# A decoder-layer kernel on eight cores: rotary keys in four column groups inside the far loop, and the samples' cross attention with queries and probabilities as the stationary operand

## The chip, the cores and the metric

The kernel runs one program on the 8 cores of one Trainium2 chip. The cores don't exchange data; each reads its own inputs from memory and writes its own outputs. The metric is the device time in microseconds of the slowest core. Differences within 2% are about what a measurement of this kernel can tell from no change.

## What is computed

One layer of a decoder is applied to a prompt of 1024 tokens and to 8 samples of 8 tokens each. Cut to what matters here:

```python
def token_mixer(h, pos, past_c, past_pe, conv_buf, p):
    q_a, c_raw, pe_raw, glu_a, glu_b = split(h @ p['w_in'])      # 384, 256, 32, 512, 512 columns
    q = (rms_norm(q_a, g_q_a) @ w_q_b)                           # 8 heads of 64 + 32
    q_nope, q_pe = q[..., :64], rope(q[..., 64:], pos)
    c_new, pe_new = rms_norm(c_raw, g_kv_a), rope(pe_raw, pos)   # the latent, the one rotary key
    # attention over c and pe (samples: 2048 past tokens from pages as well), causal
    u = glu_a * sigmoid(glu_b)
    cv = silu(layer_norm(causal_dwconv(u, conv_buf, w_dw, b_dw)))   # 31 taps
    return concat(attn, cv) @ w_out

def rope(x, pos):                       # x1, x2: the two halves of 32 features
    return concatenate([x1 * cos - x2 * sin, x2 * cos + x1 * sin])

def cross_attend(h, mem_k, mem_v, p):   # 4 heads of 256, 256 memory tokens
    s = einsum('bshd,bnhd->bhsn', h @ w_xq, mem_k) * X_SCALE
    return einsum('bhsn,bnhd->bshd', softmax(s), mem_v) @ w_xo

x = x + rms_norm(mixer(rms_norm(x)));  x = x + rms_norm(cross_attend(rms_norm(x)))
x = x + rms_norm(conv_glu_ffn(rms_norm(x)))
```

The prompt's memory keys and values are computed from mem_prompt in the kernel; each sample has cached ones of its own.

## The kernel before

Each core owns 128 prompt tokens and one sample of 8 tokens. Activations lie with features on the 128 partitions and tokens along the free dimension. `h` holds NEAR = 168 columns (32 of history, 128 own, 8 of the sample), and MAIN = 138 of them go through most products (QUERIES = 130 of the prompt, 8 of the sample). The other 864 prompt tokens (`far`) are needed for their latent and their rotary key alone. ALL = 1032 = FAR + NEAR. Everything is float32. Each product in the source is two MATMUL instructions in the trace and two weight loads, but one or more rows' worth in the list of instructions; the trace's counts are therefore twice those of the code.

The order of the work on each engine is written out by hand, one instruction stream for each engine, joined by semaphores. PSUM has 8 banks: `fill(name, bank)` makes TensorE wait until the last content of the bank was read, `full(name)` is raised when it is written, `free(name)` when it was read. The weights come as units of 512 KB through a ring of 7 slots, issued by SyncE's queue, which waits until a slot's last unit was used.

The stages in time, by the trace:

- up to 40.9 us: the gated projections, query latents, and the near part of the key latents.
- the far loop, 40.9 to 72.0 us: for each of 8 k tiles, 4 products of 432 columns (`latent_unit`) into four banks; behind k = 1 the queries (`queries_in`), behind k = 5 `q_latent`, behind k = 6 `mem_total` (the memory tokens' sum of squares over features). ScalarE squares and scales each `far` tile, VectorE adds the squares to `x_sum`.
- 72.0 to 88.5 us: TensorE computes `far_total` (each far token's sum of squares), then the rotary key from unit 13 (PE_UNIT), whose last 64 columns hold its 32 features straight and with the halves exchanged: `rotary_far` on two column groups of 64, and `key2_near` on 64 columns. Between them stand `groups_total` (the latents' sum of squares, on four column groups of 32) and `spread_groups`. Then `past_scores` for the sample's 2048 gathered tokens (`lat_t`). VectorE evicts the latents (`key_in`), takes reciprocals, scales `c`, rotates the key.
- 88.5 to 125 us: keys of two head pairs (`expand_keys`, L499), the first head's scores (L601), values (L582) and the sample's attention over its past (L532 to L566, L655). VectorE runs the convolution's 31 taps (L1272) between its other duties.
- 125 to 187.6 us: the loop over heads, each with its scores, its column maximum (`find_top` on VectorE, `turn_top` and `spread_top` on TensorE), one unit of the memory's keys or values (`memory`, split in a high and a low part: `split_hi` on ScalarE, `split_lo` mostly on GpSimd at L265) and half a pair's attention. `cv_total` at head 3 and `cv_var` at head 6 are sums over the convolution's channels, of tiles that VectorE added up first (L1469 and L1471, L1481 and L1484).
- 187.6 to 224.8 us: the output projection, the query projection of the cross attention.
- 224.8 to 253.2 us: cross attention. L755 is the scores, for the prompt with `mem_k` stationary and for the sample with `xk_s` stationary and 8 columns moving; L765 and L772 turn and spread the maximum; L785 is the product with the values, likewise; L793 the denominators. Between them stand four `memory` units.
- then the projection `xa`, the feed-forward network and the end.

VectorE reaches L1144 through a helper for every reciprocal; a reader has to go by the tile's name.

## Time and profile before

| | us |
|---|---|
| timed, three executions | 408.13, 409.04, 472.42 (median 409.04) |
| the profiled execution, its own time | 405.35 |
| its span, slowest core (core 5) | 403.5 |
| spans of the 8 cores | 401.0 to 403.5 |
| granted TensorE clock, mean over the cores' spans | 0.985 to 0.996 |

The span runs from the first to the last instruction of a core. A profiled execution's own time is 1.85 us more than its span. Busy time is the sum of an engine's instructions; where several overlap, the start-to-start distance tells more than the mean duration of one.

### The profile page before, as it was taken

To read this page: it belongs to the slowest core of one execution; us is meant where nothing else is said; L and a number is where in the kernel's file an instruction comes from. 1 tells how busy PE (TensorE), PEld (TensorE's weight loads), DVE (VectorE), ACT (ScalarE), POOL (GpSimd) and SP (SyncE) were. 2 spreads that over 40 slices of the span, in tenths; PEclk is the share of its full clock that TensorE was granted. 3 is DMA by queue.
4 is the path that set the end of the run, shared out by engine and by line. 5 is a ranking of instruction groups with operands and counts; after the bars stand their busy time and mean duration, and the time that the engine had idled before them with its cause. 6 is when DMAs were issued, how large, how long until landed. Compare 5 with 4: busy or idle time off the path is not lost.

```text
span 403.5 us, 7455 instructions; the slowest of 8 cores (401.0 to 403.5 us)
## 1 busy us (share of the span) xinstructions
PE 387.3 (96%) x2959; PEld 344.5 (85%) x2959; DVE 229.6 (57%) x523; ACT 146.2 (36%) x302; POOL 87.1 (22%) x90
## 2 busy tenths in 40 slices
PE   5999999999899999989999999999999999999992
PEld 4999766465459797979999999999999999999992
DVE  1236879998999785668173365225776555510004
ACT  2314755418654666647632241341211110101120
POOL 1300079700222585663202000112000000000002
PEclk9799999999999999999999999999999999999998
DMA  7999993288101811211799811486788899966971
GB/s 183 326 257 288 327 319 140 88 261 276 50 15 42 119 67 54 106 54 59 260 295 369 312 65 54 130 281 211 254 282 279 281 279 288 276 240 195 305 230 55
DMA packets 26708, 80.43 MB, mean 199 GB/s; under 512 B 5873, under 2 KB 8273, under 8 KB 26161
## 3 DMA queue, kind: packets, MB, share of 16 engines
q1 hardware_dynamic: 25762, 75.49, 59.1%
q0 software_dynamic: 912, 4.46, 3.6%
q8 instruction: 24, 0.39, 0.4%
q14 instruction: 10, 0.08, 0.1%
HBM read 78.79 MB, written 1.14 MB: 198 GB/s over the span
## 4 chain that ended last, share of the span: by engine, by line
PE 81%; DVE 12%; issue 2%; ACT 2%; DMA 2%; POOL 1%; SPq 1%; DVEq 0%
PE ps L288 35%; PE ps L836 10%; PE ps L331 7%; PE ps L488 6%; DVE cv L1272 4%; PE ps L499 3%; PE ps L472 3%; PE ps L601 2%; DVE top L1384 2%; PE ps L755 2%; PE ps L785 2%; DMA near<-in_near_t 2%; PE ps L633 2%; PE ps L355 1%; PE ps L547 1%
## 5 line engine op out<-in xcount | busy, mean ns | idle before, releaser
L288 PE MATMUL ps<-h,ring 128*128 128x138 f32 (+2 forms) x976 | 120.0, 285 | 0.1
L288 PEld LDWEIGHTS ps<-h,ring 128*128 128x128 f32 x976 | 118.8, 191 | 1.0 <-DMA ring<-in_units 0.3
L1272 DVE SCALAR_TENSOR_TENSOR cv<-u,vecs,cv 128x168 f32<-128x168 f32 x120 | 43.7, 434 | 0.0
L836 PE MATMUL ps<-hid,ring 128*128 128x136 f32 x352 | 40.9, 279 | 0.0
L836 PEld LDWEIGHTS ps<-hid,ring 128*128 128x128 f32 x352 | 40.8, 190 | 0.0
L1144 DVE RECIPROCAL inv_root<-root 128x138 f32<-128x138 f32 (+1 forms) x4 | 4.1, 1014 | 57.5 <-ACT root L847 57.5
L1130 ACT ACTIVATE act_g<-fconv 128x128 f32<-128x128 f32 (+1 forms) x44 | 9.0, 251 | 62.3 <-DVE fconv L1615 62.3
L1706 POOL TENSOR_TENSOR sq<-sq 128x138 f32<-128x138 f32 (+1 forms) x18 | 9.1, 507 | 98.2 <-ACT sq L1065 98.2
L1659 POOL DMA_INDIRECT lat_t<-in_cache_t,lat_rows x16 | 19.2, 1203 | 40.6 <-DMA far<-in_far_t 36.7
L1065 ACT ACTIVATE sq<-ps 128x138 f32<-128x138 f32 (+1 forms) x24 | 6.8, 285 | 50.5 <-PE ps L836 35.2
L331 PE MATMUL ps<-far,ring 128*128 128x432 f32 x64 | 23.9, 527 | 0.0
L265 POOL TENSOR_TENSOR w_lo<-ring,w_hi 128x1024 fp32r<-128x1024 f32 x5 | 11.9, 2387 | 43.4 <-ACT w_hi L967 43.4
L331 PEld LDWEIGHTS ps<-far,ring 128*128 128x128 f32 x64 | 11.9, 190 | 9.7 <-issue 9.7
L1384 DVE TENSOR_REDUCE top<-s 128x130 f32<-128x1040 f32 x8 | 16.7, 2088 | 0.4 <-ACT s L987 0.3
L1615 DVE SCALAR_TENSOR_TENSOR fconv<-g,vecs,fconv 128x138 f32<-128x138 f32 x44 | 16.0, 363 | 1.6
L265 POOL TENSOR_TENSOR past_lo<-ring,past_hi 128x1024 fp32r<-128x1024 f32 x5 | 12.7, 2538 | 18.8 <-ACT past_hi L967 18.8
L488 PE MATMUL ps<-w_hi,mem_hi 128*128 128x256 f32 x56 | 16.6, 297 | 0.0
L601 PE MATMUL ps<-q,kh 97*128 97x130 f32 x128 | 15.8, 277 | 0.0
L1727 POOL COPY last<-g 128x44 f32<-128x44 f32 x1 | 0.2, 222 | 72.0 <-DVE g L1601 72.0
L488 PE MATMUL ps<-w_hi,mem_lo 128*128 128x256 f32 x56 | 15.8, 281 | 0.0
L488 PE MATMUL ps<-w_lo,mem_hi 128*128 128x256 f32 x56 | 15.7, 281 | 0.0
L288 PE MATMUL ps<-mix,ring 128*128 128x138 f32 x128 | 15.4, 281 | 0.0
(291 smaller groups left out, 745.9 us busy)
## 6 DMA issues: line engine op xcount, KB each, us to landing
ring<-in_units SPq DMA_DIRECT2D x122, 512.0 KB, 5.4
far<-in_far_t SPq DMA_DIRECT2D x8, 432.0 KB, 10.9
mem_v<-in_mem_t SPq DMA_DIRECT2D x1, 1024.0 KB, 16.6
xk_s<-in_cache_k_t SPq DMA_DIRECT2D x1, 1024.0 KB, 8.8
xv_s<-in_cache_v_t SPq DMA_DIRECT2D x1, 1024.0 KB, 12.3
near<-in_near_t SPq DMA_DIRECT2D x4, 168.0 KB, 5.4
ring<-in_units SPq DMA_DIRECT2D x2, 256.0 KB, 4.9
uk_t<-in_w_uk_t SPq DMA_DIRECT2D x1, 512.0 KB, 18.6
```

The costliest lines, as they stand in the source:

```text
L265: engine.tensor_tensor(lo[:, :], ring[:, mem_unit(n) % RING, :], hi[:, :].bitcast(F32), ALU.subtract).then_inc(sem("w_lo_made"), 1)
L288: mm = nc.tensor.matmul(acc(name, 0, width), w[:, k, :], src[:, k, at:at + width], start=k == order[0], stop=k == order[-1])
L331: mm = nc.tensor.matmul(acc(f"key{j}_{i}", 0, width), weights(C_UNITS[0] + j)[:, k, :], src, start=k == 0, stop=k == KD - 1)
L472: mm = nc.tensor.matmul(acc(f"mem{n}", 0, N_MEM), w[:, k * P:(k + 1) * P], of[:, k, :], start=k == j == 0, stop=(k, j) == (KD - 1, 2))
L488: mm = nc.tensor.matmul(acc(name, m * width, width), of[:, k, m * P:(m + 1) * P], w[:, i * width:(i + 1) * width], start=k == j == m == 0, ...
L499: mm = nc.tensor.matmul(acc(name, 0, 512), uk[:, p, l, :], c[:, l, i * 512:(i + 1) * 512], start=l == 0, stop=l == KC - 1)
L601: mm = nc.tensor.matmul(acc(name, t % 3 * QUERIES, QUERIES), kh[0:97, hd % 4, t * P:(t + 1) * P], q[0:97, hd, 0:QUERIES], start=True, stop ...
L836: mm = nc.tensor.matmul(acc(name, 0, OUT), weights(DOWN_AT + n)[:, b, :], hid[:, k, :], start=k == 0, stop=k == KF - 1)
L1272: nc.vector.scalar_tensor_tensor(to, of, scale, to, ALU.mult, ALU.add).then_inc(sem("tapped"), 1)
L1384: nc.vector.tensor_reduce(top1[:, :], s[:, hd % SLOTS, :, :].rearrange("p t q -> p q t"), AX_X, ALU.max).then_inc(sem("top1_found"), 1)
L1615: nc.vector.scalar_tensor_tensor(to, of, scale, to, ALU.mult, ALU.add).then_inc(sem("f_tapped"), 1)
L1659: pool.indirect_dma_start(out=lat_t[:, j, :], out_offset=None, in_=A.cache_t, in_offset=bass.IndirectOffsetOnAxis(ap=lat_rows[:, j:j + 1], ...
```

## The change

There are three parts.

The first is the rotary keys. Unit 13 is loaded earlier. From k = 2 on, behind each k tile of the far loop, `rotary(k - 2)` multiplies the 32 straight features alone with all 1032 tokens, in four column groups of 258 tokens each (`rope_group`); the last group takes 90 columns of `far` and 168 of `h`. The result `key2` has token group g on partitions 32g to 32g + 31. The exchanged halves are no longer computed from the weights: VectorE scales `key2` to `raw_keys`, and one product with a permutation (`half_turned`) exchanges them. VectorE then makes two products of 128 x 258 and four sums of 32 x 258. The tokens' sums of squares are also taken in four groups (`x_total`), and `c_sq` is no longer added up on VectorE, but goes as a further set of four products into `c_total`.

Around it the order moves: `mem_total`, the reciprocal of `mem_rstd`, `mem_scale` and `mem_high(0)` come later; GpSimd starts its 16 page gathers when far tile 5 is in, not far tile 7, issues all of them and that of `past` in one run, and adds up `mem_sq` behind them; `past_scores` is in two parts around `spread_groups`.

The second: the second additions for `cv_total` and `cv_var` (L1471, L1484) fall away on VectorE, and the totals take two products instead of one.

The third is the sample's cross attention. `xq_s` holds its 8 queries padded with zeros to 32 columns for each k tile. One bank takes its scores from 8 products, with `xq_s` stationary (32 columns, head h in column group h) and `xk_s` moving (256 columns). The softmax runs along the free dimension, `xs_probs` is transposed, and 8 products with the probabilities stationary and `xv_s` moving give `xo_rows`, which are transposed back into `xo`. ScalarE loads the table of Exp earlier.

TensorE in the far loop and behind it, before: `key` latents (L331) of the last k tiles, `mem_total` (L297), `far_total` (L389), `rotary_far` (L397), `groups_total` (L408), near keys (L449, L453), `spread_groups` (L418), the start of `past_scores` (L432).

```order
L297 MATMUL ps<-mem_k,ones 128x256 [waits freed6,mem_summed]
L331 MATMUL ps<-far,ring 128x432 [waits unit_in4,h_far]
...
L389 MATMUL ps<-x_sum,ones 64x432 [waits freed7,far_summed]
...
L397 MATMUL ps<-far,ring 64x432 [waits unit_in6] x7
L408 MATMUL ps<-c_sq,ones 32x258 [waits freed6,c_summed]
L408 MATMUL ps<-c_sq,ones 32x258 x3
L408 MATMUL ps<-x_sum,pre_rstd 32x258 x4
L397 MATMUL ps<-far,ring 64x432 [waits unit_in6] x8
...
L418 MATMUL ps<-c_inv,ones 128x258 [waits freed0,c_inverted]
...
L453 MATMUL ps<-h,ring 64x168 [waits unit_in6] x4
L432 MATMUL ps<-lat_t,q_lat 64x512 [waits q_rope_set,freed6,lat_gathered,freed7]
```

The same place in the changed kernel, from the last k tile on (L342 the latents, L387 and L390 `rotary`, L413 `x_total`, L432 `groups_total`, L457 and L463 `past_scores`, L442 `spread_groups`):

```order
L342 MATMUL ps<-far,ring 128x432 [waits unit_in4,h_far]
...
L387 MATMUL ps<-far,ring 32x258 [waits unit_in6] x3
L387 MATMUL ps<-far,ring 32x90 [waits unit_in6]
L390 MATMUL ps<-h,ring 32x168 [waits unit_in6]
L413 MATMUL ps<-x_sum,ones 32x258 [waits freed4,far_summed]
...
L432 MATMUL ps<-x_sum,pre_rstd 32x258 x3
L432 MATMUL ps<-c_sq,ones 32x258 [waits c_squared]
...
L457 MATMUL ps<-lat_t,q_lat 64x512 [waits q_rope_set,freed6,lat_gathered,freed7]
...
L442 MATMUL ps<-c_inv,ones 128x258 [waits freed0,c_inverted]
```

A set of four 32-column products now follows each k tile from the third on, and the rest behind the loop is two such sets, so that `past_scores` begins ahead of the spreading of the latents' scale.

TensorE in the cross attention, before (the first head's scores, the first values):

```order
L755 MATMUL ps<-xq,mem_k 128x130 [waits freed7,x_cache_in,freed0,freed1]
L755 MATMUL ps<-xq,mem_k 128x130
L755 MATMUL ps<-xq,xk_s 128x8 x2
...
L785 MATMUL ps<-xs,mem_v 128x130 [waits freed0,freed7,x_exped]
L785 MATMUL ps<-xs,mem_v 128x130
L785 MATMUL ps<-xs,xv_s 128x8 x2
```

And changed:

```order
L772 MATMUL ps<-xq,mem_k 128x130 [waits freed3,freed2,freed1]
L772 MATMUL ps<-xq,mem_k 128x130 x3
L780 MATMUL ps<-xk_s,xq_s 32x256 [waits freed7,xq_s_set]
L780 MATMUL ps<-xk_s,xq_s 32x256 x7
...
L796 MATMUL ps<-ident,xs_probs 128x128 [waits freed3,freed7]
...
L810 MATMUL ps<-xv_s,xs_probs_t 32x256 [waits freed3]
L810 MATMUL ps<-xv_s,xs_probs_t 32x256 x7
...
L837 MATMUL ps<-ident,xo_rows 128x128 [waits freed3]
```

All products of 8 columns are gone, 32 in the code; 16 of 32 x 256 and 4 transposes stand in their place, spread between the `memory` units.

The core of the diff:

```diff
+            def rotary(k):
+                for grp in range(GROUPS):
+                    rows, at, width = rope_group(grp)
+                    mid = min(at + width, FAR)
+                    mm = nc.tensor.matmul(acc("key2", 0, mid - at, rows), weights(PE_UNIT)[:, k, 0:32], far[:, k, at:mid],
+                                          start=k == 0, stop=k == KD - 1 and mid < FAR)
+                    if mid == FAR:
+                        mm = nc.tensor.matmul(acc("key2", FAR - at, NEAR, rows), weights(PE_UNIT)[:, k, 0:32], h[:, k, :],
+                                              start=False, stop=k == KD - 1)
...
+                if k >= 2:
+                    rotary(k - 2)
...
-                if k == KD - 2:
-                    pe.wait_ge(sem("mem_summed"), 3)
-                    total("mem_total", 6, [mem_sq[:, 0, :]], N_MEM)
...
+            past_scores(0)
             spread_groups()
+            past_scores(1)
+            half_turned()
+            pe.wait_ge(sem("mem_summed"), 3)
+            total("mem_total", 5, [mem_sq[:, 0, :]], N_MEM)
...
+            nc.vector.tensor_tensor(raw_keys[:, :], acc("key2", 0, GROUP), key_rstd[:, :], ALU.mult).then_inc(free("key2"), 1)
...
+                nc.vector.tensor_tensor(key_rope[64:96, at:at + width], key_parts[rows, 0, 0:width], key_parts[rows, 1, 0:width],
+                                        ALU.add
+                                        ).then_inc(sem("key_rope_made"), 1)
...
-            pool.wait_ge(sem("far_in7"), 16)
-            for j in range(PAGES // 2):
-                gather_page(j)
-            pool.wait_ge(sem("mem_squared"), 1)
-            fold(mem_sq, KD, "mem_summed")
-            for j in range(PAGES // 2, PAGES):
+            pool.wait_ge(sem("far_in5"), 16)
+            for j in range(PAGES):
                 gather_page(j)
...
-                    dve.wait_ge(sem("cv_squares_summed"), 1)
-                    nc.vector.tensor_tensor(cv_sq[:, 0, :], cv_sq[:, 0, :], cv_sq[:, 1, :], ALU.add
...
-                    for keys, at, w in ((mem_k, 0, QUERIES), (xk_s, QUERIES, DEC_S)):
...
+            fill("xs_sample", 7)
+            for k in range(2):
+                for hd in range(XH):
+                    mm = nc.tensor.matmul(acc("xs_sample", 0, N_MEM, slice(32 * hd, 32 * hd + 32)), xq_s[:, 2 * hd + k, :],
+                                          xk_s[:, 2 * hd + k, :], start=k == 0, stop=k == 1)
...
+            wait_freed(pe, "xs_sample")
+            fill("xs_turned", 3)
...
+            wait_freed(pe, "xo_turned")
             project("xa", XO_AT, xo, range(KD), xo_ready)
```

## Rows read from the trace of the kernel before

**Rows 1.** The page: the chain that ended last, shares by engine.

```profile
PE 81%; DVE 12%; issue 2%; ACT 2%; DMA 2%; POOL 1%; SPq 1%; DVEq 0%
```

**Rows 2.** Busy time by stretch: length, PE, PEld, DVE, ACT, POOL, clock, DMA.

```profile
72.00:88.50 16.50, 16.24 (x126) 9.01 (x125) 15.89 (x21) 3.12 (x5) 6.28 (x6) 1.00 0.56 167
88.50:125.00 36.50, 35.02 (x190) 20.92 (x190) 34.42 (x81) 22.55 (x36) 4.76 (x2) 1.00 0.37 122
125.00:187.60 62.60, 60.41 (x523) 52.82 (x522) 46.43 (x67) 39.49 (x72) 37.08 (x29) 1.00 0.27 73
...
224.70:253.20 28.50, 28.50 (x243) 28.15 (x242) 14.20 (x23) 7.58 (x14) 0.00 (x0) 1.00 0.37 124
```

**Rows 3.** PE in order of time, 66 to 89 us: start, length, instructions.

```profile
69.04 3.06 PE L331 MATMUL ps<-far,ring 128*128 128x432 f32 x8
...
72.81 3.07 PE L397 MATMUL ps<-far,ring 128*64 128x432 f32 x16
75.81 0.64 PE L408 MATMUL ps<-c_sq,ones 128*32 128x258 f32 x8
76.27 0.62 PE L408 MATMUL ps<-x_sum,pre_rstd 128*32 128x258 f32 x8
76.82 3.12 PE L397 MATMUL ps<-far,ring 128*64 128x432 f32 x16
...
81.34 0.72 PE L418 MATMUL ps<-c_inv,ones 1*128 1x258 f32 x8 [0.26 <-DVE c_inv L1144]
...
88.45 7.13 PE L499 MATMUL ps<-c,uk 128*128 128x512 f32 x16
```

**Rows 4.** DVE in order of time, 72 to 103 us.

```profile
75.64 2.39 DVE L1217 TENSOR_SCALAR c<-ps,vecs 128x432 f32<-128x432 f32 x4
...
79.53 1.76 DVE L1144 RECIPROCAL c_inv<-c_inv 128x258 f32<-128x258 f32 x1
...
85.19 2.48 DVE L1342 TENSOR_TENSOR c<-c,ps 128x516 f32<-128x516 f32 x4
...
99.26 2.05 DVE L1384 TENSOR_REDUCE top<-s 128x130 f32<-128x1040 f32 x1
```

**Rows 5.** PE at 108 us: its one longer wait between 88.5 and 125 us.

```profile
108.23 3.67 PE L547 MATMUL ps<-past,probs_t 128*64 128x256 f32 x32 [1.48 <-ACT probs_t L1019]
```

**Rows 6.** POOL's page gathers: minimum, median, maximum ns; first, last start; time to landing.

```profile
L1659 POOL DMA_INDIRECT lat_t<-in_cache_t,lat_rows x16: 942/955/2167, 50.8 to 77.5; - x16
...
DMA to landing us min/median/max: 2.8/4.2/7.5
```

**Rows 7.** DVE in order of time on core 5: the addition at L1484.

```profile
171.16 2.57 DVE L1484 TENSOR_TENSOR cv_sq<-cv_sq 128x168 f32<-128x168 f32 x1
```

**Rows 8.** POOL on core 5 at that time.

```profile
171.15 2.39 POOL L265 TENSOR_TENSOR w_lo<-ring,w_hi 128x1024 fp32r<-128x1024 f32 x1 [1.32 <-ACT w_hi L967]
```

**Rows 9.** PE on core 5 next: its one longer wait between 125 and 187.6 us.

```profile
177.21 0.43 PE L611 MATMUL ps<-ident,top 128*65 128x128 f32 x2 [1.77 <-DVE top L1384]
```

**Rows 10.** DVE on core 6: the same addition.

```profile
170.87 0.33 DVE L1484 TENSOR_TENSOR cv_sq<-cv_sq 128x168 f32<-128x168 f32 x1
```

**Rows 11.** Span and clock of core 6.

```profile
core 6: 401.0 us, clock 0.987
```

**Rows 12.** The chain in order of time, 125 to 190 us: scores of one head.

```profile
130.35 1.81 PE ps L601 x16
```

**Rows 13.** The chain in order of time, 222 to 256 us.

```profile
224.82 7.04 PE ps L755 x64
231.87 2.97 PE ps L488 x24
234.84 0.87 PE ps L765 x8
...
242.33 2.58 PE ps L785 x24
...
253.23 2.82 PE ps L288 x23
```

More of the change, by code:

```diff
@@ L796, in _ @@
                 if f == 4:
+                    wait_freed(pe, "xo_sample")
+                    fill("xo_turned", 3)
+                    for k in range(2):
+                        mm = nc.tensor.transpose(acc("xo_turned", k * P, P), xo_rows[:, k * P:(k + 1) * P], ident[:, :])
+                    mm.then_inc(full("xo_turned"), 1)
                     memory(2 * KD - 1, 7)
@@ L1012, in _ @@
             copy_values(1)
-            mem_high(1)
+            for i in range(2):
+                mem_high(i)
             copy_values(2)
@@ L1357, in _ @@
                                     ).then_inc(sem("s_top_parts"), 1)
-            mem_scale(4)
+            reciprocal(mem_rstd[:, :], mem_rstd[:, :], "mem_total", "inverted")
+            dve.wait_ge(sem("inverted"), 4)
+            dve.wait_ge(sem("mem_squared"), 1)
+            for k in range(0, KD, 4):
+                mem_scale(k)
             taps(12)
```

250 lines of the change are left out of this document (138 added, 112 removed).

## The prediction

> **What bounds the kernel now.** I read the chain of waits first: TensorE holds 81% of it [rows 1]. The table by stretch then says where TensorE is not full: it works 16.24 of 16.50 us between 72 and 88.5 us, 35.02 of 36.50 up to 125 us, 60.41 of 62.60 up to 187.6 us, and all of 28.50 us in the cross attention [rows 2]. So an instruction taken from TensorE shortens the kernel, except just ahead of one of its few waits, where VectorE or ScalarE is as late as it is. There are three places of this kind: VectorE's scaling of the latents, which ends at 87.67 us (85.19 + 2.48), 0.8 us before `expand_keys` at 88.45 [rows 3, 4]; the wait of 1.48 us at L547 for the turned probabilities [rows 5]; and 1.77 us at L611 in the loop over heads [rows 9]. Elsewhere VectorE's savings (it loses some 5 us of work on the rotary key) are worth nothing by themselves.
>
> **Price of a set of four column groups.** The rows have it: eight instructions of 32 x 258 start at 75.81, the next eight at 76.27, the next line at 76.82 [rows 3]. That is 0.46 and 0.55 us for four products, where one product of 432 columns on the full array takes 2.91 / 4 = 0.73 us (69.04 to about 71.95, [rows 3]); by columns, 258 would be 0.44. So four products on four column groups take the time of one. I take 0.50 for a set that stands alone between wide products, bounds 0.43 and 0.60. The fourth group has two narrower products (90 and 168 columns), so two more weight loads; no row has that, and I let it lie within the same bounds.
>
> In the far loop the array goes from 128 columns to 32 and back six times. The row shows 0.15 us of loss in the pair of L408 sets (1.01 us against 4 x 0.215 by columns), which enter from 64 columns and leave to 64. The Trainium skill says in "TensorEngine Tiling (Array Packing)", Key Properties, that a change of the tiling mode drains TensorE; that speaks against spreading the sets over the loop. By that rule the price is a drain per change, and the trace agrees with one of this small size. If each of 12 changes cost a whole wide product's 0.36 us an instruction, the loop would lose 4 us, and the first part would gain nothing.
>
> **Part one, TensorE up to `expand_keys`.** The far loop starts unchanged at 40.87. Six sets add 6 x 0.50 = 3.0, and `mem_total` (0.43 by the same rate) leaves, so it ends near 74.6 in place of 72.04. Then x_total 0.5, two sets 0.95, `groups_total` with three sets in place of two 1.4: 77.4. The first half of `past_scores` is 2.75 (the whole, 82.7 to 88.45, is 5.8 with the tail of L453 in it, [rows 3]): 80.1. Spreading 0.7: 80.8. The second half: 83.6.
>
> What is late next is VectorE. ScalarE's last `c_sq` is done 0.63 behind the last latent, at 74.7. VectorE: `key_in` 2.39 to 77.1; it waits for c_inv's root (77.4 + 0.5), the reciprocal is 1.7 [rows 4], 79.6. It scales `c` from the first spread product, 80.5, for 2.48 [rows 4] to 83.0. Then `key_rstd`'s reciprocal 1.7 (same size as c_inv), `raw_keys` 0.4: 85.1. `half_turned` is queued on TensorE and waits for this from 83.6, so a new wait of 1.5 us arises there, and behind it stand `mem_total` and `expand_keys`. TensorE: half_turned and mem_total 2 x 0.45, `expand_keys` starts at 86.1 in place of 88.45. Gain here 2.3; bounds 1.3 (sets at 0.6, VectorE 0.5 later) and 3.4 (no wait beyond the set prices).
>
> Up to L547: `expand_keys`, new scores and scores take their old 9.6 us, to 95.8. VectorE from 85.1: two products, four sums of 32 x 258 (0.44 each), new_rope, the maximum of the past scores 1.2, then `mem_rstd` 1.75 and all eight `mem_scale` (3.3; four of them stood earlier before), taps(12), the new mask: s_own at 96.2. TensorE waits 0.4 at `swap_tops` for it, which it didn't before. find_top(0) ends at 98.7 in place of 101.31 [rows 4], and its old distance to L547 is 6.9 [rows 4, 5], so L547 starts at 105.7: gain 2.5. ScalarE has one `mem_high` (1.05) more in front of the probabilities, and is done with it at 104.2, just when VectorE's second maximum is there. I take 2.5 for part one, 1.3 to 3.5.
>
> Covers. The gathers start with far tile 5. Far tile 7 was in at 50.8; two tiles of 432 KB are some 2.7 us at about 330 GB/s, the most that the page's slices show, and unit 13, now ahead of the tiles, less the smaller angle tables, puts back 1.3: start 49.4. At 1.22 to 1.6 us a gather (0.955 plus 0.27 of issue; the last eight before took 1.6) the last is issued at 69 to 75 and lands 2.8 to 7.5 us later [rows 6], 72 to 82, for a use at 77.4. The likely value, 1.35 us each and 4.2 to land, gives 75.2. So this is covered, but thinly. The sum of `mem_sq` on GpSimd ends some 5 us behind them, for a use at 84.5: covered.
>
> **Part two, the convolution's sums.** L1484 is an addition of 128 x 168. On core 5 it takes 2.57 us, started 0.01 us behind GpSimd's 2.39 us subtraction [rows 7, 8]; on core 6 it takes 0.33 [rows 10]. On seven of eight cores it is the long one. It stands in front of `find_top(7)`, and the wait of 1.77 us at L611 is its consequence [rows 9]; core 6 has no such wait and the shortest span, 401.0 us, 2.5 below core 5 [rows 11]. The change removes L1484. The next on VectorE has one operand in PSUM, as has the one behind. The Trainium skill, "SBUF — State Buffer", section Who interferes with whom, has the rule: a VectorE instruction with two SBUF inputs and a GpSimd instruction that reads SBUF exclude each other for the whole instruction. By that rule L1484 is held and the two behind it are not, so that the stall would not move on; the trace agrees. Gain 1.77, against two more products in the totals, 2 x 0.26 on a full TensorE. Sum 1.25; bounds -0.5 (the stall moves to another addition) and 1.8.
>
> **Part three, the cross attention.** L755: 64 instructions take 7.04 us [rows 13]. Half have 8 columns, half 130. Sixteen of 130 columns take 1.81 us in L601 [rows 12], 0.113 each, so the 32 that stay take 3.6, and 3.4 goes. L785 has the same numbers, 24 in 2.58 [rows 13], 6.9 in all; 3.3 goes. Added: two sets each for xs_sample and xo_sample, 2 x 0.95, and two transposes twice, 2 x 0.45 (half of L765's eight instructions, 0.87 / 2, [rows 13]): 2.8.
>
> Now the waits, from T = 0 at L755's start. Scores 3.6, xs_sample to 4.6, a `memory` unit 2.97 [rows 13] to 7.6, x_top to 8.4. `xs_turned` needs the exponential on ScalarE. That is queued behind `split_hi(MEM_XQ + 2)`, which waits for the `memory` unit to release w_hi at 7.6, takes 1.06, then 0.4: 9.1. TensorE waits 0.7. The further steps are covered: turned 9.6, `memory` 12.4, x_tops 13.3, xo_sample 14.3, `memory` 17.1, five value tiles and two denominators 20.5, xo_turned 20.9, `memory` 23.8, three value tiles 25.3 with 0.2 for `mem_v`'s copy. Then `wait_freed(xo_turned)`: VectorE's copy stands behind `xo_sum2`, 0.4. The projection starts at 25.7, before at 253.23 - 224.82 = 28.41. Gain 2.7; bounds 1.7 and 3.6.
>
> **Sum.** 2.5 + 1.25 + 2.7 = 6.4 us, from 403.5 to 397.1 of span, and from 405.35 to 398.9 as this profiled execution's own time. The runs timed lie higher, 408.13 and 409.04; the median of those shown less the sum is 402.6. I predict 402.4. The bounds of the three parts together give 400 to 406.5 from that median; as the kernel before itself spreads from 405.35 to 409.04, I open the low end to 398.
>
> **Rivals.** (a) Slower: the four column groups inside the loop don't overlap as L408's do, because with two products in the fourth group and a change of mode on each side each set costs more. There are 14 sets (8 rotary, x_total, one more in groups_total, 4 in the cross attention). The kernel breaks even when a set costs 0.5 + 6.4 / 14 = 0.96 us. Were they serial, 4 x 0.43 = 1.7 us a set, 14 x 1.2 = 17 us more, less 6.4: about 419. For it: no row has these mixed sets. Against it: L408's 0.46 and 0.55. Chance 4%. (b) The gathers land late, at 79 to 82 in place of 77.4: TensorE waits 2 to 4 us in front of `past_scores`, and part one is gone: 405 to 406. For it: the spread of [rows 6]; against it: the start 1.4 us earlier and no sum between. Chance 15%. (c) The stall of L1484 moves on, to L1481 or another addition of two SBUF tiles, since all of VectorE's and GpSimd's phases shift: 404.2. Chance 12%. (d) Better than summed: TensorE's new waits at half_turned, swap_tops and xs_turned don't arise and each part reaches its upper bound: 3.5 + 1.8 + 3.6 = 8.9, 400.1 or below. Chance 18%. (e) The change is thinner than it reads because each wait is filled by VectorE's chain as before; gain 3 to 4, 405.5, within the range. Chance 8%. My forecast, 400.9 to 404: 43%.
>
> **Chances.** Faster by over 2% means below 400.9: all of (d) and the low edge of the forecast, 0.24. Slower by over 2% is (a), less its mild half, plus disturbances, 0.03. Within 2%: 0.73. Low 398, high 407.
>
> **What would show it.** Each set at 0.45 to 0.6 us start to start in the far loop; `past_scores` from 77.4; a wait of 1.5 us before `half_turned`; `expand_keys` at 86.1; L547's successor at 105.7 with a wait of about 1 us; no VectorE addition above 0.6 us near 171 and no wait at `turn_top(7)`; 25.7 us from the first score to `xa`. I am wrong if the sets cost 0.7 or more, if a wait for `lat_gathered` appears, or if VectorE's chain to s_own takes longer than 11 us from raw_keys.

## The result, and the profile after

The changed kernel is faster by 0.6%, less than the 2% that count as a clear difference here: the ratio of its runs to those of the kernel before is 0.9939, 95% interval 0.9911 to 0.9968, some 2.5 us of the 6.4 forecast. The bare medians, 422.82 us against 408.81, can't be compared, because in 12 of the 20 runs of the changed kernel two or more cores ran at a lower clock, which made most of these runs some 17 us longer, and the ratio leaves such runs of both kernels out. The others lie at 404.87 to 407.73 us. The profiled execution took 406.24 us.

Spans by core, core 7 the slowest. Before, cores 0 and 7 had 402.8 and 403.5:

```profile
core 0: 399.6 us, clock 0.992
...
core 5: 403.5 us, clock 0.990
...
core 7: 404.4 us, clock 0.990
```

So there are two questions: why core 0 gained 3.2 us and not 6.4, and why cores 5 and 7 gained nothing. The table is made from the starts of TensorE's lines in order of time (us between them):

| stretch | before, core 0 | forecast change | after, core 0 | after, core 7 |
|---|---|---|---|---|
| far loop to `expand_keys` | 47.57 | -2.3 | 47.80 | 50.31 |
| `expand_keys` to the past probabilities' product (L547, now L565) | 19.79 | -0.2 | 19.75 | 20.17 |
| from there to the first memory product | 13.88 | 0 | 13.88 | 13.88 |
| first memory product to cv_total | 33.79 | 0 | 34.61 | 34.60 |
| cv_total to cv_var | 21.59 | -1.5 | 20.04 | 20.05 |
| cv_var to the output projection | 10.08 | +0.26 | 10.36 | 10.36 |
| projection to the first cross score | 37.09 | 0 | 37.11 | 38.35 |
| first cross score to `xa` | 28.42 | -2.7 | 25.87 | 25.88 |

TensorE on core 0 in the far loop, one piece with its set of four groups, the answer to [rows 3]:

```profile
55.03 3.17 PE L342 MATMUL ps<-far,ring 128*128 128x432 f32 x8
58.13 0.42 PE L387 MATMUL ps<-far,ring 128*32 128x258 f32 x5
...
58.70 3.17 PE L342 MATMUL ps<-far,ring 128*128 128x432 f32 x8
```

A piece of the loop with its set is now 3.67 us, 55.03 to 58.70, where a piece was 2.91. The set itself takes 0.57, but the piece behind it takes 3.10 instead of 2.91, so a set costs 0.77. Behind the loop sets stand at 75.51, 75.94 and 76.38: 0.43 each.

Then TensorE and VectorE up to `expand_keys`, still core 0:

```profile
76.38 0.63 PE L432 MATMUL ps<-x_sum,pre_rstd 128*32 128x258 f32 x8
76.81 1.07 PE L432 MATMUL ps<-c_sq,ones 128*32 128x258 f32 x16
78.55 1.94 PE L457 MATMUL ps<-lat_t,q_lat 128*64 128x512 f32 x8 [0.67 <-ACT c_inv L890]
...
81.30 0.72 PE L442 MATMUL ps<-c_inv,ones 1*128 1x258 f32 x8
...
86.86 0.67 PE L422 MATMUL ps<-raw_keys,half_turn 128*128 128x258 f32 x2 [2.11 <-issue]
87.37 0.59 PE L308 MATMUL ps<-mem_k,ones 128*128 128x256 f32 x2
87.81 2.74 PE L517 MATMUL ps<-c,uk 128*128 128x512 f32 x6
```

```profile
75.28 2.39 DVE L1270 TENSOR_SCALAR c<-ps,vecs 128x432 f32<-128x432 f32 x4 [8.11 <-ACT c_sq L930]
78.44 1.77 DVE L1197 RECIPROCAL c_inv<-c_inv 128x258 f32<-128x258 f32 x1 [0.76 <-ACT c_inv L890]
82.13 2.50 DVE L1372 TENSOR_TENSOR c<-c,ps 128x516 f32<-128x516 f32 x4 [1.92 <-PE ps L442]
84.54 1.76 DVE L1197 RECIPROCAL key_rstd<-key_rstd 128x258 f32<-128x258 f32 x1
86.34 0.43 DVE L1377 TENSOR_TENSOR raw_keys<-ps,key_rstd 128x258 f32<-128x258 f32 x1
```

VectorE idles for 8.11, 0.76 and 1.92 us, then works through a reciprocal that needed nothing later than 76.24, while TensorE stands still for 2.11 us at `half_turned`. "issue" there is the wait for `raw_keys`, 86.77, behind which it starts.

Core 7 has two losses that core 0 lacks. First, in the sixth piece of the loop some of TensorE's instructions follow each other only after 0.73 us, where 0.36 is the rule, with nothing named that it waits for. Second, after the idle time at `half_turned` its clock is granted at half:

```profile
63.04 0.63 PE L342 MATMUL ps<-far,ring 128*128 128x432 f32 x1
64.39 0.52 PE L342 MATMUL ps<-far,ring 128*128 128x432 f32 x1 [0.72 <-issue]
65.13 0.52 PE L342 MATMUL ps<-far,ring 128*128 128x432 f32 x1 [0.22 <-issue]
65.86 1.97 PE L342 MATMUL ps<-far,ring 128*128 128x432 f32 x5 [0.20 <-issue]
```

```profile
86.00:88.00 2.00, 1.04 (x18) 0.79 (x14) 2.00 (x3) 0.00 (x0) 0.00 (x0) 1.00 1.03 244
88.00:90.00 2.00, 0.85 (x2) 0.79 (x3) 1.44 (x3) 0.00 (x0) 0.00 (x0) 0.79 1.02 293
90.00:92.00 2.00, 2.00 (x5) 1.21 (x5) 1.53 (x4) 0.76 (x2) 0.00 (x0) 0.50 0.94 309
92.00:94.00 2.00, 2.00 (x6) 0.82 (x5) 1.90 (x4) 1.51 (x3) 0.00 (x0) 0.86 0.78 238
```

The second fence has the columns of [rows 2]; the clock is the third number from the end, 0.50 of 2.4 GHz being the lower level. Cores 4, 5 and 7 show this fall, cores 5 and 7 the spaced issues (I call them slow issues).

On GpSimd (core 0) the first low part of a weight unit, beside 2.35 us before:

```profile
106.03 9.20 POOL L276 TENSOR_TENSOR w_lo<-ring,w_hi 128x1024 fp32r<-128x1024 f32 x1 [27.20 <-ACT w_hi L1009]
```

And VectorE just ahead of and beside it, and the taps that it runs when GpSimd's instruction ends; all have two operands in SBUF:

```profile
105.80 1.20 DVE L1298 TENSOR_TENSOR mem_lo<-mem_v,mem_hi 128x1024 fp32r<-128x1024 f32 x1
106.94 3.72 DVE L1315 SCALAR_TENSOR_TENSOR cv<-u,vecs,cv 128x168 f32<-128x168 f32 x12
...
114.18 5.47 DVE L1315 SCALAR_TENSOR_TENSOR cv<-u,vecs,cv 128x168 f32<-128x168 f32 x8
```

Those eight taps took 4.62 us at the same place before. VectorE finds the next column maximum later, and TensorE waits for it, which it did not before; this is most of the 0.82 us that the stretch to cv_total grew:

```profile
130.07 0.43 PE L629 MATMUL ps<-ident,top 128*65 128x128 f32 x2 [0.73 <-DVE top L1428]
```

The parts that came out as forecast, the answers to [rows 7], [rows 9] and [rows 13]. The one addition that is left on VectorE is short, TensorE's transposes of the tops have no wait, and in the cross attention the scores, the samples' set pair and the wait at `xs_turned` are there:

```profile
171.08 0.50 DVE L1522 TENSOR_TENSOR cv_sq<-cv_sq 128x336 f32<-128x336 f32 x1
```

```profile
175.82 0.43 PE L629 MATMUL ps<-ident,top 128*65 128x128 f32 x2
...
223.56 3.73 PE L772 MATMUL ps<-xq,mem_k 128*128 128x130 f32 x32
227.23 1.07 PE L780 MATMUL ps<-xk_s,xq_s 128*32 128x256 f32 x16
...
232.87 0.44 PE L796 MATMUL ps<-ident,xs_probs 128*128 128x128 f32 x2 [0.64 <-ACT xs_probs L1155]
...
249.43 2.74 PE L299 MATMUL ps<-xo,ring 128*128 128x138 f32 x21 [0.32 <-DVE xo L1632]
```

### The profile page after: what moved, and what is told of

It is laid out like the page before. It is cut to its first block, busy times and chain, and to the rows that moved or that the text cites. A ratio compares the mean times of both kernels' runs of the same rounds, so it can differ in the third digit from the quotient of the medians.

```text
span 404.4 us, 7516 instructions; the slowest of 8 cores (399.6 to 404.4 us)
## 1 busy us (share of the span) xinstructions
PE 384.5 (95%) x2981; PEld 338.9 (84%) x2981; DVE 218.4 (54%) x523; ACT 147.0 (36%) x305; POOL 96.0 (24%) x91
## 4 chain that ended last, share of the span: by engine, by line
PE 79%; DVE 9%; DMA 5%; issue 2%; ACT 2%; SPq 1%; POOL 1%; DVEq 0%
PE ps L299 33%; PE ps L879 10%; PE ps L342 7%; PE ps L506 4%; DVE cv L1315 4%; PE ps L517 4%; DMA ring<-in_units 4%; PE ps L490 4%; PE ps L619 3%; PE ps L651 2%; DMA near<-in_near_t 2%; DVE top L1428 2%; PE ps L366 1%; PE ps L308 1%; PE ps L822 1%
## 5 line engine op out<-in xcount | busy, mean ns | idle before, releaser
L1315 DVE SCALAR_TENSOR_TENSOR cv<-u,vecs,cv 128x168 f32<-128x168 f32 x120 | 40.9, 407 | 0.0
L276 POOL TENSOR_TENSOR w_lo<-ring,w_hi 128x1024 fp32r<-128x1024 f32 x5 | 19.3, 3859 | 48.4 <-ACT w_hi L1009 48.4
L1715 POOL DMA_INDIRECT lat_t<-in_cache_t,lat_rows x16 | 20.5, 1283 | 38.1 <-DMA far<-in_far_t 34.0
L342 PE MATMUL ps<-far,ring 128*128 128x432 f32 x64 | 25.3, 534 | 1.1 <-issue 1.1
L342 PEld LDWEIGHTS ps<-far,ring 128*128 128x128 f32 x64 | 11.7, 189 | 11.2 <-issue 11.1
L299 PE MATMUL ps<-xo,ring 128*128 128x138 f32 x128 | 15.4, 281 | 0.3 <-DVE xo L1632 0.3
L299 PEld LDWEIGHTS ps<-xo,ring 128*128 128x128 f32 x128 | 15.2, 189 | 0.5 <-DVE xo L1632 0.5
```

The lines of the kernel that those rows point to most:

```text
L276: engine.tensor_tensor(lo[:, :], ring[:, mem_unit(n) % RING, :], hi[:, :].bitcast(F32), ALU.subtract).then_inc(sem("w_lo_made"), 1)
L299: mm = nc.tensor.matmul(acc(name, 0, width), w[:, k, :], src[:, k, at:at + width], start=k == order[0], stop=k == order[-1])
L342: mm = nc.tensor.matmul(acc(f"key{j}_{i}", 0, width), weights(C_UNITS[0] + j)[:, k, :], src, start=k == 0, stop=k == KD - 1)
L1315: nc.vector.scalar_tensor_tensor(to, of, scale, to, ALU.mult, ALU.add).then_inc(sem("tapped"), 1)
L1715: pool.indirect_dma_start(out=lat_t[:, j, :], out_offset=None, in_=A.cache_t, in_offset=bass.IndirectOffsetOnAxis(ap=lat_rows[:, j:j + 1], ...
```

## The experiments

All times are against the kernel before, run beside them. "Mean core" is the mean over cores and timed runs of the span less the same of the kernel before: it says what the kernel gained where no single core holds it up.

| | ratio | 95% interval | mean core, us | median of all runs, us |
|---|---|---|---|---|
| e1 cross attention alone | 0.9937 | 0.9895 to 0.9980 | -2.4 | 404.02 |
| e2 rotary keys alone | 1.0071 | 1.0050 to 1.0092 | +2.2 | 409.76 |
| e3 changed, sets behind the loop | 0.9985 | 0.9957 to 1.0013 | -2.2 | 406.75 |
| e4 changed, reciprocal earlier | 0.9919 | 0.9890 to 0.9947 | -3.7 | 403.01 |
| e5 e4, sets behind, new order | 0.9856 | 0.9835 to 0.9877 | -6.8 | 401.04 |
| e7 e4, earlier rounding | 0.9904 | 0.9866 to 0.9942 | -5.1 | 402.32 |
| e8 e4, gathers late | 1.0369 | 1.0348 to 1.0390 | +14.4 | 421.58 |
| e9 e5 and e7 | 0.9882 | 0.9850 to 0.9913 | -6.7 | 400.15 |
| e10 e9, gathers early | 0.9805 | 0.9791 to 0.9818 | -8.1 | 398.12 |
| e11 e7, pause in the gathers | 0.9954 | 0.9935 to 0.9972 | -2.4 | 403.97 |
| e12 e7, gathers early | 0.9883 | 0.9818 to 0.9949 | -4.9 | 401.69 |

e6 (pairs) has one comparable run, 403.46 us beside 406.52, so I use its trace alone. Only e8 differs from the kernel before by clearly more than 2%, and e10 by just about 2%; what each of the others shows is read from single stretches of the traces, which agree between undisturbed cores to a few hundredths of a microsecond.

**e1 and e2, the parts alone.** e1 takes the change's lines from `xs` to `xo_turned`, e2 all its lines on the rotary keys, with the gathers and the memory's sum as they moved. The core of each:

```diff
-                    for keys, at, w in ((mem_k, 0, QUERIES), (xk_s, QUERIES, DEC_S)):
...
+                    mm = nc.tensor.matmul(acc("xs_sample", 0, N_MEM, slice(32 * hd, 32 * hd + 32)), xq_s[:, 2 * hd + k, :],
+                                          xk_s[:, 2 * hd + k, :], start=k == 0, stop=k == 1)
```

```diff
+                if k >= 2:
+                    rotary(k - 2)
...
-                rotary_far(k)
```

> The kernel before with the turned cross attention alone; rotary keys and the sums of the convolution's norm as before. Theory A (the forecast's third part holds and stands by itself): from the first scores of the cross attention to its output projection 28.4 us become 25.9, all else stays, the span is 2.5 us shorter and the ratio to the kernel before about 0.994. Theory B (the 2.55 us seen in the changed kernel depend on what the other parts moved, or other cores lose them to late transfers): less than 1 us, ratio above 0.997.

> The kernel before with the rotary keys in four column groups alone. Theory A (this part is where the forecast failed: six sets inside the far loop cost 0.77 us each and not 0.50, and VectorE's chain to the key expansion ends in an idle TensorE of 2.1 us): the first key expansion begins within 0.3 us of where it began before on cores 0 to 3, later by up to 2.5 us on cores 4, 5 and 7 whose clock falls, and the product of w_lo(0) comes later; the whole is 0 to 1.5 us slower, ratio 1.000 to 1.004. Theory B (the rotary keys gain their 2.5 us, and the combination with the other parts loses them): ratio 0.994.

e1: 28.42 us became 25.85 to 25.88 on the eight cores and the rest stayed; theory A, -2.55 us, with 2.7 forecast. e2: `expand_keys` comes 47.80 us behind the loop's start on the best cores (4, 5, 7), 47.57 before, and up to 50.09 on core 3. So the rotary keys are where the forecast failed, and alone they are a loss, larger than I expected (1.0071, where 1.000 to 1.004 was expected): the stretch to cv_total is 34.6 to 34.7 us as in the changed kernel, the wait of 1.77 us in the loop over heads is still there in e2, and on cores 0, 3 and 7 the clock falls behind it, which makes the stretch from cv_var to the projection 11.5 to 11.6 us instead of 10.08. The kernel before shows that on core 4 alone.

**e3, where the sets stand.**

```diff
-                if k >= 2:
-                    rotary(k - 2)
...
-            for k in range(KD - 2, KD):
+            for k in range(KD):
                 rotary(k)
```

> The changed kernel with all eight rotary sets behind the far loop, none in it. Theory A (a set costs 0.44 us beside sets and 0.77 us between 128-column products, since each change of the column mode leaves a weight load bare): the last latents end 3.9 us earlier, eight sets take 3.5 us, and through VectorE's chain the first key expansion on core 0 begins at about 85.9 instead of 87.8; the time falls by 2 us or somewhat more. Theory B (a set costs 0.77 us wherever it stands, because its four products share one memory or one moving port): eight sets take 6.2 us, the key expansion begins at 88 or later and nothing is gained. Theory C (VectorE's chain alone sets the start and its start is not set by the latents): the key expansion stays at 87.8.

On cores 4 to 7 theory A: eight sets at 0.43 us each and `expand_keys` 46.1 us behind the loop's start on cores 4 to 6, 47.80 with the sets inside, a gain of 1.7 (47.0 on core 7, whose clock falls just ahead of it). On cores 0 to 3 the slow issues came, now among the sets. Core 3, in order of time:

```profile
73.49 0.98 PE L387 MATMUL ps<-far,ring 128*32 128x258 f32 x7
74.82 0.24 PE L387 MATMUL ps<-far,ring 128*32 128x90 f32 x1 [0.35 <-issue]
75.55 0.32 PE L390 MATMUL ps<-h,ring 128*32 128x168 f32 x1 [0.50 <-issue]
76.37 0.30 PE L390 MATMUL ps<-h,ring 128*32 128x168 f32 x1 [0.50 <-issue]
77.22 0.68 PE L387 MATMUL ps<-far,ring 128*32 128x258 f32 x5 [0.54 <-issue]
```

From 73.49 to 77.22 us one set goes out, ten instructions in 3.73 us, where the sets ahead of it take 0.43; then the clock is at half until 80.5. That core reaches `expand_keys` 4.9 us later than core 4 does, and the slowest core is what is timed: the ratio is 0.9985, where theory A wanted a gain of 2 us. The DMA view of the same core for 73.5 to 77.2 us lists one queue, GpSimd's; the queue that brings instructions, which the view shows in other stretches, moved nothing:

```profile
q0 software_dynamic: 94, 0.30, 37.5%
...
past<-in_cache_c,page_rows POOLq DMA_INDIRECT x1, 11.7
```

**e4, the reciprocal on VectorE.**

```diff
             reciprocal(c_inv[:, :], c_inv[:, :], "c_total", "c_inverted")
+            reciprocal(key_rstd[:, :], key_rstd[:, :], "x_total", "inverted")
...
-            reciprocal(key_rstd[:, :], key_rstd[:, :], "x_total", "inverted")
             dve.wait_ge(sem("inverted"), 3)
```

> The changed kernel with one line moved: VectorE inverts the key norm's root (1.76 us) directly behind the inverse of the latents' root, while it would wait for the spread groups, and not behind the scaling of the latents. Theory A (TensorE's idle 2.1 us ahead of the half-turn product is this reciprocal, queued on VectorE ahead of the one operand of that product): half-turn product on core 0 at 85.1 instead of 86.9, key expansion at 86.1 instead of 87.8, no fall of the granted clock at 88 to 93 us on cores 4, 5 and 7 and so 0.8 to 1.6 us more there; the time falls by 1.7 to 3 us. Theory B (the key expansion waits for another thing that comes about as late, or the gain is given back at the next wait): less than 0.7 us.

Theory A. VectorE, then TensorE, on core 4:

```profile
79.70 1.71 DVE L1197 RECIPROCAL key_rstd<-key_rstd 128x258 f32<-128x258 f32 x1
81.71 2.50 DVE L1373 TENSOR_TENSOR c<-c,ps 128x516 f32<-128x516 f32 x4 [0.30 <-PE ps L442]
84.12 0.42 DVE L1377 TENSOR_TENSOR raw_keys<-ps,key_rstd 128x258 f32<-128x258 f32 x1
```

```profile
84.64 0.67 PE L422 MATMUL ps<-raw_keys,half_turn 128*128 128x258 f32 x2 [0.31 <-issue]
85.15 0.59 PE L308 MATMUL ps<-mem_k,ones 128*128 128x256 f32 x2
85.59 4.88 PE L517 MATMUL ps<-c,uk 128*128 128x512 f32 x11
```

The reciprocal fills the wait for the spread groups, 0.31 us of idle time stay of 2.11, `expand_keys` is 46.0 us behind the loop's start instead of 47.80 on the five cores without slow issues, and no core's clock falls there. Slow issues stay on cores 0, 1 and 3, at 62 to 70 us, and behind them the clock of core 0 falls at 70 to 73 us.

**e5 and e6, less TensorE work ahead of the expansion.** e5, with `c_total` in bank 7 and the call in the loop gone, too:

```diff
-            for k in range(KD - 2, KD):
+            for k in range(2):
+                rotary(k)
+            groups_total()
+            for k in range(2, KD):
                 rotary(k)
             last_of_unit[PE_UNIT] = "key2"
-            groups_total()
+            spread_groups()
             past_scores(0)
-            spread_groups()
             past_scores(1)
```

and e6, the last four sets behind the loop, `c_total` in bank 7 as well:

```diff
-                if k >= 2:
-                    rotary(k - 2)
+                if k in (3, 5):
+                    rotary(k - 3)
+                    rotary(k - 2)
```

> The kernel of e4 with no rotary set in the far loop: two of them behind the total of the squares, then the latents' totals, then the other six, then the spread of the latents' norm ahead of both score groups of the past pages; the latents' totals take bank 7 instead of 6. Theory A (TensorE's own work between the far loop's end and the key expansion is the bound once VectorE's chain is taken off it, and a set beside sets costs 0.44 us): loop end at 71.3, then 12.5 us of work, key expansion at 84 on a core without slow issues, 3.8 us earlier than in the changed kernel and 2.1 us earlier than in e4. Theory B (runs of small products bring stretches in which TensorE issues one product in 0.73 us, as in e3 on cores 0 to 3): four or so of the cores lose 2 to 4.4 us among the sets, and the time, that of the slowest core, is no better than that of e4, ratio 0.992 to 0.997. Both can hold at once: then the best cores gain and the slowest do not.

> The kernel of e4 with the rotary sets in pairs: two behind the sixth-from-last and two behind the third-from-last of the far loop's eight pieces (behind pieces 3 and 5), the last four behind the loop; the latents' totals in bank 7. Theory A (the extra price of a set in the loop is the change of the column mode and its bare weight load, 0.33 us for each place at which sets are put in, whatever their number): a pair costs 1.2 us instead of 1.54, the loop is 2.2 us shorter, two more sets stand behind it for 0.9 us, and the key expansion comes about 1.3 us earlier than in e4, with 0.6 us more from the bank. Theory B (the extra price goes with each set): a pair costs 1.54 us and the gain is 0.7 us less. If slow issues come with dense small products, fewer cores show them than in e5.

e5: `expand_keys` at 43.08 us behind the loop's start on cores 4 to 7, 82.99 on core 4 (84 expected), and cores 0 to 3 are 1.9 to 2.7 us behind by slow issues: both theories. The wait of 0.67 us for the root of c_inv is gone, with the other bank and the new order. The ratio, 0.9856, is better than the 0.992 to 0.997 that theory B expected of the slowest core. e6, a pair of sets and the two pieces ahead of it, on core 0:

```profile
50.08 5.96 PE L342 MATMUL ps<-far,ring 128*128 128x432 f32 x16
55.97 0.42 PE L387 MATMUL ps<-far,ring 128*32 128x258 f32 x5
...
56.99 6.07 PE L342 MATMUL ps<-far,ring 128*128 128x432 f32 x16
```

6.91 us, less two pieces at 2.91, is 1.09 for a pair: 0.55 a set, where a lone one costs 0.77 and one among others 0.43. The extra is 0.34 us for a lone set and 0.23 for a pair, so it goes with the place at which the column mode changes, not with each set: theory A. `expand_keys` comes 44.55 us behind the loop's start on the six cores without slow issues.

**e7, GpSimd's first low part.**

```diff
+            split_hi(0)
             for i in range(2):
                 mem_high(i)
             copy_values(2)
-            split_hi(0)
```

> The kernel of e4 with ScalarE's first rounding of a weight unit (the input of GpSimd's first low part) ahead of the two roundings of the memory rows. Theory A (GpSimd's first low part takes 9.2 to 9.7 us instead of 2.35 because VectorE begins its low parts of the memory rows and the taps first): it starts near 106, some 2 us earlier, finds VectorE in work on one-sided operands and takes 2.4 to 4 us; the unit's slot is free 5 us or more earlier, the stretch from the first memory product to the total of the convolution's norm is 33.8 us again instead of 34.6, and the time falls by 0.8 us. Theory B (the 0.8 us come from elsewhere, the stretch's taps): the low part is short but the stretch stays at 34.6.

Theory A, on core 0:

```profile
102.64 2.89 POOL L276 TENSOR_TENSOR w_lo<-ring,w_hi 128x1024 fp32r<-128x1024 f32 x1 [23.09 <-ACT w_hi L1009]
```

GpSimd begins 2.2 us ahead of the low part of the memory rows (104.83) instead of 0.2 behind, and takes 2.89 us instead of 9.20. The eight taps that took 5.47 us take 4.61, TensorE's wait of 0.73 us for the next column maximum is gone on every core, and the stretch to cv_total is 33.78 us on every core, where it was 34.6.

**e8, e11 and e12, what the slow issues need.** The edits of e8 (on e4), e11 (on e7) and e12 (on e7), in this order:

```diff
             pool.wait_ge(sem("far_in5"), 16)
+            wait_freed(pool, "q_lat")
```

```diff
-            for j in range(PAGES):
+            for j in range(PAGES // 2):
+                gather_page(j)
+            pool.wait_ge(sem("mem_squared"), 1)
+            fold(mem_sq, KD, "mem_summed")
+            for j in range(PAGES // 2, PAGES):
                 gather_page(j)
...
-            pool.wait_ge(sem("mem_squared"), 1)
-            fold(mem_sq, KD, "mem_summed")
```

```diff
-            pool.wait_ge(sem("far_in5"), 16)
+            pool.wait_ge(sem("far_in3"), 16)
```

> The kernel of e4 with the sixteen gathers of the past pages held back until the queries' latent form is out of its bank (68 us instead of 50). This costs time at the past pages' scores, which then wait for the gathers to about 92 us; it is made for the stretch of 60 to 68 us alone. Theory A (the stretches in which TensorE issues a product in 0.73 us instead of 0.36, seen at 63 to 70 us on two of the eight cores in the changed kernel, in e2 and in e4, come from GpSimd's indirect transfers that run then): no core shows them between 60 and 68 us, and they may come later. Theory B (they go with TensorE's own program, the many short products): one to three cores show them at 63 to 68 us as before.

> The kernel of e7 with GpSimd's order of the kernel before: eight gathers, the three sums of the memory's squares, eight gathers. Made for the stretch of 60 to 68 us alone; the past pages' scores then wait for the last gathers, so that the time is up to 4 us longer. Theory A (slow issues at 63 to 68 us need gathers at 60 to 65 us, where the kernel before had this pause of 4.5 us): no core of eight shows them there, though TensorE's program is that of e7. Theory B (TensorE's program alone): one or more cores show them there as in e7 (two of eight), e4 (two) and the changed kernel (two).

> The kernel of e7, sets in the far loop, with the gathers started at the fourth far tile as in e10. Made to ask what the earlier gathers did in e10. Theory A (a stretch of slow issues needs gathers running at the place in TensorE's program where short products are dense; for the kernel with sets in the loop that place comes at 63 to 68 us, and the earlier gathers still run until 70 us): some cores, one to three, show it there as in e7, and the ratio stays at 0.990. Theory B (it is the late start of the gathers, at 48 to 50 us, or their last third, that matters): no core shows it, all cores' spans lie within 2 us as in e10, and the ratio is 0.986 or less.

In all three TensorE's program is that of e4 or e7. e8: no slow issue at 60 to 68 us on any core; with the gathers running from 70 us, they come from 78 us on, on cores 0 to 3, and last until 86 to 95 us. Core 0:

```profile
79.83 0.63 PE L432 MATMUL ps<-c_sq,ones 128*32 128x258 f32 x3 [0.82 <-issue]
81.25 1.10 PE L432 MATMUL ps<-c_sq,ones 128*32 128x258 f32 x4 [0.79 <-issue]
83.38 1.07 PE L432 MATMUL ps<-c_sq,ones 128*32 128x258 f32 x3 [1.03 <-issue]
```

e11: with GpSimd out of the gathers from 61.4 to 65.9 us, none at 63 to 68 on any core, but at 76 to 80 on cores 4 to 7, when the second eight run. e12: gathers from 42 to 69.6 us, and the slow issues are at 63 to 66 us again, on cores 5 and 7, as in theory A. Core 7:

```profile
61.96 0.63 PE L342 MATMUL ps<-far,ring 128*128 128x432 f32 x1
63.35 0.52 PE L342 MATMUL ps<-far,ring 128*128 128x432 f32 x1 [0.76 <-issue]
```

So two things must meet: GpSimd's gathers at that time, and a certain part of TensorE's program. Even both aren't enough, since at least four cores of each kernel have both and no slow issue. In every kernel the cores with slow issues lie on one die (cores 0 to 3 are one, 4 to 7 the other): among cores 0 to 3 in e2 to e8, among cores 4 to 7 in the changed kernel, e9, e11 and e12. e1 to e4 ran on one chip, e5 to e8 on another, e9 to e11 on a third, so the die may go with the chip. What on the die is shared, and with whom, isn't shown.

**e9 and e10, the two together.** e9 has the edits of e5 and e7 and no other, e10 that of e12 as well.

> The kernel of e5 with the earlier rounding of e7. If the two are worth what they showed apart (e5 2.0 us beyond e4 on the mean core, e7 0.8 us from the first memory product to the total of the convolution's norm), the key expansion begins where it did in e5, that stretch takes 33.8 us, and the ratio to the kernel before is 0.983 to 0.985. If VectorE's order, which e5 moves, gives GpSimd the late start again, the stretch stays at 34.6 us and the ratio at 0.9855.

> The kernel of e9 with the gathers of the past pages started when the fourth far tile has landed (about 43 us) and not the sixth (48 to 50 us). Theory A (the stretches of 0.73 us a product need GpSimd's gathers to run beside many short products, as e8 suggests, where they left 63 to 68 us and came at 78 to 84 us): the gathers are over at about 69 us, before the rotary sets and totals at 71 to 77 us, no core slows there, and cores 0 to 3 reach the key expansion 2 to 2.7 us earlier than in e5, like the others, ratio 0.978 to 0.981. Theory B (they go with TensorE's program alone): cores 0 to 3 slow at 73 to 77 us as in e5, and nothing is gained. Theory C: the earlier gathers take transfers from the last far tiles, and the far loop waits 1 us or more for them.

e9 had 33.78 us to cv_total, as in e7, and `expand_keys` at 43.08 us behind the loop's start on cores 0 to 3, but 45.0 to 45.8 on cores 4 to 7 by slow issues at 73 to 77 us (in e5 cores 0 to 3 had them); its time, 0.9882, is worse than I expected. e10 starts the gathers 6 us earlier; GpSimd issues them from 42.5 to 70.5 us on core 4, so that it is done when the sets begin at 71. Cores 0 to 5 have 43.08 us each; on cores 6 and 7 of the one profiled execution (407.98 us, not among the five of seven runs that the ratio uses) TensorE lost some 10 us between 64 and 78 us, most of it standing. In the runs of the ratio the spans of all cores lie within 392.9 and 396.7 us, and the ratio is 0.9805, the best version: 7.9 us below the kernel before. Theory A on the six cores; the far loop doesn't wait for the last tiles, its pieces keep their distance. But on core 0 GpSimd's queue still moved 1.59 MB from 71.4 to 77 us, beside the sets, without slow issues: transfers in flight alone don't bring them.

## Why the prediction was wrong, and where it was right

The kernel became faster, as forecast, but by 2.5 us instead of 6.4. The step that failed is the price of the sets in the far loop, 0.50 us taken and 0.77 measured, with a wait for a bank that the sum of part one left out; the other two parts came out nearly as forecast. On core 7, the slowest, slow issues and the lower clock took another 2.9 us up to the probabilities' product.

**Part one, forecast +2.5 us, measured about -0.2 on core 0 and -3.1 on core 7: this term failed.** By its steps:

- "I take 0.50 for a set that stands alone between wide products": 0.77. Six of them make 1.6 us. The prediction weighed the change of mode and read its price from L408, which enters from 64 columns and leaves to 64; between 128 and 32 columns the first weight load isn't hidden, 0.62 us of idle loader ahead of the set and the 0.19 us longer piece behind it. The rule of the Trainium skill, "TensorEngine Tiling (Array Packing)", Key Properties, that a change of the tiling mode drains TensorE, agrees with e3 and e6. In these runs going to 32 columns and back costs 0.23 to 0.34 us. The bound of 0.60 was too tight: six sets lose 6 x (0.77 - 0.43) = 2.0 us to the changes, between the 0.4 that the sum held and the far end of 4 us that the text itself named.
- "The first half of past_scores" was put right behind `groups_total`. It waits 0.67 us for the root of c_inv, because its bank 6 is c_total's. The order of banks shows that, and I hadn't followed it. With the sets it makes `past_scores` start 2.0 us later than forecast, counted from the loop's start.
- "A new wait of 1.5 us" at `half_turned`: 2.11. Right in kind; the chain from the latents' scaling to `raw_keys` is as forecast, but it starts late. In all `expand_keys` comes 2.57 us later than forecast, more than the gain of 2.3 forecast there. e4 shows that 1.8 us of this wait was VectorE's order alone.
- The prediction asked which engine is late next, but not what an idle TensorE brings: in the changed kernel three cores of eight fell to the lower clock behind the 2.11 us, in e2 and e3 four each. That costs 1.3 to 1.5 us on each of these cores up to the probabilities' product.
- Slow issues: not foreseen, 1.5 to 1.6 us on cores 5 and 7, and these two are the slowest.
- Rival (b), late gathers: no wait for `lat_gathered` appears. The first gather began at 47.7 to 50.9 us (49.6 on core 5, 49.4 forecast) and the sixteenth at 72.0 to 74.0.
- Of the three signs of being wrong that the prediction named, the first came, sets at 0.7 or more, and the second, a wait for `lat_gathered`, did not. The third, a chain of over 11 us from `raw_keys` to s_own, says little: it took 11.2 us, and the prediction's own sum had 11.1.
- Up to the probabilities' product: 0.58 us at `swap_tops` for 0.4, 0.70 at L565 for about 1. Right.

**Part two, +1.25.** The stall of L1484 and the wait at L611 are gone on every core, 21.59 to 20.04 us and 0.28 us for the second product: 1.27. Right, and rival (c) wrong. Core 6, which had no stall before, loses 0.57 us by it (19.76 to 20.05 and 10.07 to 10.35). But 0.82 us went 50 us earlier to the same rivalry between VectorE and GpSimd: the forecast counted one `mem_high` more on ScalarE, 1.05 us, and didn't ask what stands behind it. It is `split_hi(0)`, the input of GpSimd's first low part. Before, that part began at 104.84 us on core 0 and VectorE's `mem_lo` at 106.06; now it begins 0.2 us behind VectorE, ends at 115.23, and then holds up VectorE's taps in its turn. e7 undoes this. What the Trainium skill says in "SBUF — State Buffer", Who interferes with whom, that the shared ports are an exclusive lock and that the order of issue decides who blocks, fits both sides here (2.89 us when GpSimd is first, 9.20 when VectorE is). In the rows GpSimd did not get in between VectorE's back-to-back instructions, from 106.0 to 113.0 us, but stood for these 7 us.

**Part three, +2.7.** 2.55 on all cores, alone (e1) and in the changed kernel. The scores at 3.67 for 3.6, the pair of sets at 1.00 for 0.95, the wait at `xs_turned` 0.64 for 0.7. Right. Here the sets stand in pairs of 256 columns, so that one change of mode is shared by two.

**Sum on core 0.** -0.2 where 2.5 was forecast, -0.8 where nothing was, 1.27 and 2.55: 2.8 us; with a loop that began 0.4 us earlier, the span fell by 3.2. The time followed core 7, whose span rose by 0.9. Of its losses, 1.25 us are between the projection and the first cross score, where the profile names one wait of 0.63 us for a weight unit; single cores show 0.4 to 1.6 us more than the usual 37.1 there in every kernel (0.9 on core 5 of e1, 0.7 on core 0 of e2), and I have no cause for it.

## What to carry to other kernels

Narrow products on column groups are cheap among themselves and dear when strewn among wide ones: put them together, and read the price of a mode change from a place with the same two modes. When a new short chain runs through a second engine, list what is queued ahead of each of its steps and what that needs; here one reciprocal moved by a few lines was worth 1.8 us and the clock of three cores. And a change is worth what its slowest core gains: compare all cores' traces before explaining one.

## What the runs showed of the hardware beyond that

Between the first 20 us and the last stretch of the span, the granted clock fell to the lower level only behind a stretch in which TensorE stood or issued slowly, and not on all cores: behind 2.11 us of idle time on 3, 4 and 4 cores of eight (changed kernel, e2, e3), behind 1.77 us on 1 and 3 (before, e2), behind the waits of 2.0 to 2.8 us for the gathers in e11 on one of four, behind slow issues on single cores (cores 1 and 3 of e3, core 0 of e4, core 1 of e6), in e10's standstill, and on all cores in e8, where TensorE creeps or waits for the gathers for 8 us and more. Behind the wait of 1.44 to 1.49 us at L547 it fell on none of 16 cores (before, e1), and behind 0.3 to 0.6 us ahead of `half_turned` on none (e4, e6, e7, e12).

Slow issues were seen in none of 16 core traces of the kernel before and e1, and on two to four cores in every kernel with the new rotary keys but e10, whose profiled execution has them only inside that standstill on cores 6 and 7. They are about as slow for narrow as for wide instructions: on core 7 of the changed kernel instructions of 432 columns are some 0.73 us apart, and in e3 a set of ten narrow instructions takes 3.73 us. In each profile they lie on the cores of one die. They went or moved when the gathers did. That they come from the bringing of instructions would fit their being tied to a place in the program, but no such transfer ran at 73.5 to 77.2 us on core 3 of e3, nor at 72 to 77 us on core 1 of e5 or core 7 of e9. In the changed kernel one packet of it moved at 63 to 66 us on core 7, and one on core 0, which has no slow issues. This is open.
